# Moving the weight subtractions to GpSimd and the expert diagonals to VectorE in a two-layer hybrid decoder with retrieved experts

## The chip, the cores and the metric

One core of one Trainium2 chip runs the whole program. The metric is the device time of one execution in microseconds (us). The core has five engines that run their own queues and meet only at semaphores: TensorE (PE in the profile, its weight loads PEld), VectorE (DVE), ScalarE (ACT), GpSimd (POOL), and SyncE (SP), which here only issues transfers. Sixteen DMA engines move the data between HBM and SBUF.

## The reference

Two layers over 256 tokens of width 1024, all in float32. Cut to what matters:

```python
for i in range(2):
    proj = h @ w_in[i]              # one projection for three mixers: attention with
                                    # forget gates, multi-scale pooling, gated DeltaNet
    merged = sum(sigmoid(gate_n) * (branch_n @ w_branch[i, n]) for n in range(3))
    h = layer_norm(ALPHA * h + merged @ w_out[i])
    q  = h @ peer_wq[i]             # 8 heads, two halves of 128
    s1, s2 = q_half1 @ keys1, q_half2 @ keys2
    # per token and head: top 16 of s1, top 16 of s2, top 16 of their sums
    idx, wts = top16(top16(s1) + top16(s2)), softmax(top 16 scores)
    a   = gelu(einsum('thkd,td->thk', u_tab[idx], h)) * wts
    ffn = einsum('thk,thkd->td', a, v_tab[idx])
    h = layer_norm(ALPHA * h + ffn + sigmoid(h @ ple_gate[i]) * (p[i] @ ple_proj[i]))
```

Each token uses 8 x 16 = 128 experts of 16384; an expert is a row of u and a row of v, 1024 numbers each, kept side by side (8 KB).

## The kernel before

**Order of the work.** A list of steps (`steps()`, `STEPS`) is written out by hand, and every engine walks through the same list and does its part of each step: `("gdn", 0, 1)` is the second half of the first convolution group's projection, `("pg", c, b)` the gate projection for column half c and token block b, `("select", g)` the choice of the top 16 for expert head g, `("experts", b)` the expert stage of block b. So the place of a step in the list is its place in the queue of each engine that has a part in it. Each step that ends in PSUM has one of 6 banks in rotation.

**Projections.** The weights come in pieces of 128x1024 into a ring of 7 slots (`raw`), issued by SyncE as slots come free. A product in float32 precision is made of three faster ones (`mm3`, lines 520 to 524): a rounded part `w_hi`, made by ScalarE (line 834, a ring of 6), and the rest `w_lo = raw - w_hi`, which VectorE writes over the raw piece (line 1121, `split_lo`). Four pieces make a group, 48 matmuls of 512 columns or 96 of 256. `SPLIT_AT` says at which step ScalarE makes the next group's `w_hi`: at the first step of the group before. `LO_SPLIT_AT` does so for VectorE's subtractions, two pieces at the first step of the group before and two at its middle; for the group behind `("out", 1, ...)` all four stand at `("out", 1, 1)`, ahead of that step's residual add (line 1377) and of the layer norm `("ln1", 1)`. The first group of a layer has its own places: `("smallT",)` in layer 0, and `("ln2", 1)` for the next layer. GpSimd has, in the mixers, one subtraction for the small projection (line 458) and 16 masks in the triangular solve (line 465).

**Selection.** `select_head` on VectorE does 20 linked passes for one head of 128 tokens and then waits for the exponential of the top scores (`texp_ready`), which ScalarE makes at the step `("texp", g)`. Heads 0 and 1 of block 0 are selected ahead of the expert stage, the others in it, two heads ahead, a piece of the selection behind each dot product (`next(choose, None)`).

**Expert stage.** A row is one rank of one head for the 128 tokens of a block: GpSimd gathers 128 experts, 1 MB, into one of 8 slots (line 487); VectorE takes the dot product with h in place and its sum (line 1215); ScalarE applies Gelu (892), multiplies with the weight (895) and scales the identity to a diagonal 128x128 (898, four buffers); TensorE multiplies the diagonal with the v half into `acc` (567, two halves of 512 columns), and then the slot is free (`row_used`). 16 rows are a head, 8 heads a block, 2 blocks a layer, 512 rows in all. Slots 6 and 7 hold the transposed activations until the last projection, so they are gathered only behind `("pg", 1, 1)`. The last two heads of block 1 have no selection beside them; one of them has the layer norm of block 0. Behind the block VectorE adds `acc` to `base` (line 1182).

## Time and profile before

| what | value |
|---|---|
| median of 3 runs | 2176.3 us (2170.43 to 2177.09) |
| profiled execution | 2176.3 us, span 2174.5 us |
| PE busy | 1833.6 us (84%) |
| DVE busy | 1416.6 us (65%) |
| ACT busy | 1025.8 us (47%) |
| POOL busy | 760.4 us (35%) |
| mean granted TensorE clock | 0.967 |
| bytes read from HBM | 654.17 MB, 301 GB/s over the span |

The profiled execution's own time is 1.8 us over its span, from the first to the last instruction. Busy times are shares of the whole span and mix stages with different limits: in the first 450 us and again from 1085 to 1530 us the core does mixers and projections, between and behind these it does the experts. A row of a group gives the line, engine, operation and shapes, then the busy time with the mean of one in ns, then the idle time of the engine ahead of these instructions and what ended most of it.

### The profile page before, as it was taken

To read this page: it belongs to the slowest core of one execution; us is meant where nothing else is said; L and a number is where in the kernel's file an instruction comes from. 1 tells how busy PE (TensorE), PEld (TensorE's weight loads), DVE (VectorE), ACT (ScalarE), POOL (GpSimd) and SP (SyncE) were. 2 spreads that over 40 slices of the span, in tenths; PEclk is the share of its full clock that TensorE was granted. 3 is DMA by queue.
4 is the path that set the end of the run, shared out by engine and by line. 5 is a ranking of instruction groups with operands and counts; after the bars stand their busy time and mean duration, and the time that the engine had idled before them with its cause. 6 is when DMAs were issued, how large, how long until landed. Compare 5 with 4: busy or idle time off the path is not lost. (4 is left out here: it accounts for less than half of the span.)

```text
span 2174.5 us, 29162 instructions
## 1 busy us (share of the span) xinstructions
PE 1833.6 (84%) x7040; PEld 1080.4 (50%) x7040; DVE 1416.6 (65%) x3386; ACT 1025.8 (47%) x2321; POOL 760.4 (35%) x604
## 2 busy tenths in 40 slices
PE   8999998978778788788799999989787887888776
PEld 7987776932222222223288877769322322322222
DVE  5764465587777777776567535555877776877764
ACT  5743444444454444445347344544545544444443
POOL 0010000135555556665300100001466565565562
PEclk9999999999999999999989999999999999999999
DMA  7411444689999999999744124446799999999996
GB/s 258 143 60 60 153 137 146 221 351 427 428 427 428 427 426 428 428 427 428 330 139 146 46 78 136 140 161 242 289 427 428 428 427 427 427 428 427 428 427 292
DMA packets 105487, 656.28 MB, mean 302 GB/s; under 512 B 11712, under 2 KB 11840, under 8 KB 39232
## 3 DMA queue, kind: packets, MB, share of 16 engines
q0 software_dynamic: 74592, 542.36, 59.3%
q1 hardware_dynamic: 30816, 112.91, 15.5%
q8 instruction: 45, 0.74, 0.1%
q14 instruction: 34, 0.28, 0.0%
HBM read 654.17 MB, written 1.05 MB: 301 GB/s over the span
## 5 line engine op out<-in xcount | busy, mean ns | idle before, releaser
L567 PE MATMUL acc<-arena 128*128 128x512 f32 x1536 | 755.8, 622 | 239.3 <-ACT arena L898 238.4
L487 POOL DMA_INDIRECT arena<-experts_dram,stage x384 | 541.3, 1410 | 337.0 <-PE acc L567 228.1
L1215 DVE CUSTOM_DVE_ANT_0 arena<-arena,h 128x1024 f32<-128x1024 f32 x384 | 471.1, 1227 | 253.2 <-DMA arena<-experts_dram,stage 163.0
L567 PEld LDWEIGHTS acc<-arena 128*128 128x128 f32 x1536 | 270.2, 192 | 713.8 <-issue 712.9
L892 ACT ACTIVATE gel<-dots 128x1 f32<-128x1 f32 x512 | 103.1, 201 | 519.6 <-DVE dots L1215 519.0
L1121 DVE TENSOR_TENSOR raw_r<-raw,w_hi 128x1024 fp32r<-128x1024 f32 x200 | 236.6, 1221 | 148.0 <-ACT w_hi L834 146.8
L567 PE MATMUL acc<-hidden,arena 128*128 128x512 f32 x512 | 251.9, 627 | 27.2 <-ACT arena L898 25.8
L834 ACT ACTIVATE w_hi<-raw 128x1024 fp32r<-128x1024 f32 x200 | 202.8, 1053 | 126.6 <-DMA raw<-weights_dram 96.7
L898 ACT ACTIVATE arena<-cst,gw 128x128 f32<-128x128 f32 x512 | 205.6, 402 | 88.1 <-ACT gw L895 41.9
L487 POOL DMA_INDIRECT hidden<-experts_dram,stage x128 | 161.4, 1261 | 136.4 <-PE acc L567 101.4
L1215 DVE CUSTOM_DVE_ANT_0 hidden<-hidden,h 128x1024 f32<-128x1024 f32 x128 | 156.9, 1228 | 66.5 <-issue 39.5
L567 PEld LDWEIGHTS acc<-hidden,arena 128*128 128x128 f32 x512 | 98.5, 202 | 183.8 <-issue 183.7
L895 ACT ACTIVATE gw<-gel,wst 128x1 f32<-128x1 f32 x512 | 150.7, 294 | 47.5 <-ACT gel L892 0.4
L522 PE MATMUL psum<-w_hi,hidden_r 128*128 128x512 f32 x416 | 164.2, 395 | 3.5 <-DVE hidden_r L1259 3.5
L522 PE MATMUL psum<-hidden_r,w_hi 128*128 128x256 f32 x576 | 166.0, 288 | 0.0
L523 PE MATMUL psum<-hidden_r,w_hi 128*128 128x256 f32 x576 | 163.3, 283 | 0.0
L524 PE MATMUL psum<-hidden_r,raw_r 128*128 128x256 f32 x576 | 163.2, 283 | 0.0
L524 PE MATMUL psum<-w_hi,hidden_r 128*128 128x512 f32 x416 | 162.3, 390 | 0.0
L523 PE MATMUL psum<-raw_r,hidden_r 128*128 128x512 f32 x416 | 162.1, 390 | 0.0
L468 POOL DMA_DIRECT2D lnr<-lnrows_dram x2 | 1.2, 600 | 375.6 <-DVE h L1112 375.6
L465 POOL TENSOR_TENSOR arena<-arena,cst 128x512 f32<-128x512 f32 x16 | 20.0, 1269 | 310.9 <-PE psum L683 310.9
L522 PEld LDWEIGHTS psum<-hidden_r,w_hi 128*128 128x128 f32 x576 | 110.9, 192 | 1.4 <-issue 1.0
(248 smaller groups left out, 2241.7 us busy)
## 6 DMA issues: line engine op xcount, KB each, us to landing
raw<-weights_dram SPq DMA_DIRECT2D x208, 512.0 KB, 3.4
arena<-experts_dram,stage POOLq DMA_INDIRECT x384, 13.7
lnr<-lnrows_dram POOLq DMA_DIRECT2D x4, 1024.0 KB, 5.2
hidden<-experts_dram,stage POOLq DMA_INDIRECT x128, 13.7
cst<-consts_dram SPq DMA_DIRECT2D x1, 1640.0 KB, 15.1
par<-params_dram POOLq DMA_DIRECT2D x2, 616.0 KB, 10.5
h<-x_dram SPq DMA_DIRECT2D x2, 512.0 KB, 5.2
out_dram<-h SPq DMA_DIRECT2D x2, 512.0 KB, 5.3
```

What stands on the lines that cost most here:

```text
L465: nc.gpsimd.tensor_tensor(heads(Xm[:, b, :]), heads(lt[:, b, :]), each(lev(l + 1), GH), ALU.mult).then_inc(x_ready, 1)
L487: nc.gpsimd.indirect_dma_start(slots[i % RING][:, :], None, experts[:, :], bass.IndirectOffsetOnAxis(stage[:, i:i + 1], 0)).then_inc(slot_ ...
L522: mm(dst, left[0], right[0], start=start, stop=False)
L523: mm(dst, left[0], right[1], start=False, stop=False)
L524: return mm(dst, left[1], right[0], start=False, stop=stop)
L567: last = mm(acc[:, c * 512:(c + 1) * 512], diag[:, i % 4, :], slots[i % RING][:, D + c * 512:D + (c + 1) * 512], start=False, stop=ends)
L834: AC(w_hi[:, n % HIS, :], raw[:, raw_slot(L, piece), :], ACT.Copy).then_inc(w_hi_ready, 1)
L892: AC(gel[:, i:i + 1], dots[:, i:i + 1], ACT.Gelu).then_inc(dot_used, 1)
L895: link(AC(gw[:, i:i + 1], gel[:, i:i + 1], ACT.Copy, scale=wst[:, i:i + 1]), r if looped else None)
L898: AC(diag[:, i % 4, :], ident, ACT.Copy, scale=gw[:, i:i + 1]).then_inc(diag_ready, 1)
L1121: TT(w_lo[:, s, :], raw[:, s, :], w_hi[:, n % HIS, :].bitcast(F32), ALU.subtract).then_inc(w_lo_ready, 1)
L1215: nc.vector.tensor_tensor_reduce(slots[s][:, 0:D], slots[s][:, 0:D], h[:, b, :], 1.0, 0.0, ALU.mult, ALU.add, dots[:, i:i + 1]).then_inc(d ...
```

## The change

Four edits.

1. `w_lo` is made by GpSimd for all groups but one, at the step where ScalarE makes `w_hi` (`SPLIT_AT`, all four pieces together). The second pg group (`DVE_SPLIT`, 4 pieces a layer) stays on VectorE, at `("pg", 0, 0)`. The first group of the next layer is subtracted by GpSimd at `("ln2", 1)`. There are two semaphores in place of one.
2. The diagonals are made by VectorE with one tensor_scalar (identity times Gelu times weight), two rows behind the dot. ScalarE keeps the Gelu and the exponential. VectorE copies the head's 16 weights.
3. `("texp", 0)` moves behind `("wq", 3, 0)`.
4. `("select", 1)` moves from behind `("pg", 0, 1)` to behind `("wq", 3, 1)`; `("texp", 1)` stays behind `("pg", 0, 1)`.

```diff
-    s += [("select", 0), ("texp", 0), ("wq", 2, 0), ("wq", 2, 1), ("wq", 3, 0), ("wq", 3, 1)]
+    s += [("select", 0), ("wq", 2, 0), ("wq", 2, 1), ("wq", 3, 0), ("texp", 0), ("wq", 3, 1), ("select", 1)]
     s += [("sc", b, g) for g in range(2, 4) for b in range(2)]
-    s += [("pg", 0, 0), ("pg", 0, 1), ("select", 1), ("texp", 1), ("pg", 1, 0), ("pg", 1, 1)]
+    s += [("pg", 0, 0), ("pg", 0, 1), ("texp", 1), ("pg", 1, 0), ("pg", 1, 1)]
...
+DVE_SPLIT = GROUP_OF["pg", 1, 0]
...
@@ GpSimd
+            def split_lo(L, piece):
+                n, s = split_number(L, piece), raw_slot(L, piece)
+                pool.wait_ge(w_hi_ready, n + 1)
+                nc.gpsimd.tensor_tensor(w_lo[:, s, :], raw[:, s, :], w_hi[:, n % HIS, :].bitcast(F32), ALU.subtract).then_inc(w_lo_ready, 1)
...
+                    if SPLIT_AT.get(step) != DVE_SPLIT:
+                        for piece in split_at(L, step):
+                            split_lo(*piece)
...
@@ ScalarE, expert stage
-                            act.wait_ge(idx_ready, r + (g0 + 1))
-                            act.nop(nofuse=True)
-                            AC(wst[:, :], wts[:, bass.ds(r * TOPK + b * RANKS, TOPK)], ACT.Copy).then_inc(wts_staged, 1)
...
                                 act.wait_ge(dot_ready, r * TOPK + (n0 + i + 1))
                                 act.nop(nofuse=True)
-                                AC(gel[:, i:i + 1], dots[:, i:i + 1], ACT.Gelu).then_inc(dot_used, 1)
...
-                                link(AC(gw[:, i:i + 1], gel[:, i:i + 1], ACT.Copy, scale=wst[:, i:i + 1]), r if looped else None)
-                                act.wait_ge(row_used, r * TOPK + (n0 + i + RING - 3))
-                                act.nop(nofuse=True)
-                                AC(diag[:, i % 4, :], ident, ACT.Copy, scale=gw[:, i:i + 1]).then_inc(diag_ready, 1)
+                                AC(gel[:, i:i + 1], dots[:, i:i + 1], ACT.Gelu).then_inc(gelu_ready, 1)
...
@@ VectorE
-                    for piece in LO_SPLIT_AT.get(step, ()):
-                        split_lo(L, piece)
...
-                    if step == ("ln2", 1):
-                        for piece in first_group(L + 1):
+                    if SPLIT_AT.get(step) == DVE_SPLIT:
+                        for piece in split_at(L, step):
                             split_lo(*piece)
...
+                            dve.wait_ge(diag_ready, r * TOPK + (n0 + 1))
+                            dve.wait_ge(idx_ready, r + (g0 + 1))
+                            dve.nop(nofuse=True)
+                            CP(wst[:, :], wts[:, bass.ds(r * TOPK + b * RANKS, TOPK)]).then_inc(wts_staged, 1)
...
-                            for i in range(TOPK):
...
-                                dve.wait_ge(dot_used, r * TOPK + (n0 + i + 1))
...
+                            for i in range(TOPK + 2):
+                                if i < TOPK:
+                                    s = i % RING
+                                    dve.wait_ge(slot_in[s], r * 32 + (n0 // RING + i // RING + 1) * 16)
+                                    dve.nop(nofuse=True)
+                                    nc.vector.tensor_tensor_reduce(slots[s][:, 0:D], slots[s][:, 0:D], h[:, b, :], 1.0, 0.0, ALU.mult, ALU.add, dots[:, i:i + 1]).then_inc(dot_ready, 1)
+                                    next(choose, None)
+                                if i >= 2:
+                                    j = i - 2
...
+                                    dve.wait_ge(gelu_ready, r * TOPK + (n0 + j + 1))
+                                    dve.wait_ge(row_used, r * TOPK + (n0 + j + RING - 3))
+                                    dve.nop(nofuse=True)
+                                    TS(diag[:, j % 4, :], ident, gel[:, j:j + 1], wst[:, j:j + 1], ALU.mult, ALU.mult).then_inc(diag_ready, 1)
```

What stands in VectorE's queue at the end of select(1), in layer 0. Before, the selection's last steps are followed by the second pg group's passes over `base` (lines 1383, 1384), and then by the expert loop:

```order
L1088 TENSOR_REDUCE arena<-arena 128x16 [waits dve_step]
L1090 TENSOR_SCALAR idxu<-arena 128x16 [waits dve_step]
L1094 TENSOR_REDUCE tsum<-arena 128x1 [waits texp_ready]
L1095 RECIPROCAL trec<-tsum 128x1 [waits dve_step]
L1096 TENSOR_SCALAR wts<-arena,trec 128x16 [waits dve_step]
L1383 TENSOR_TENSOR arena<-arena 128x512 [waits bank_drained3,bank_drained4]
L1384 SCALAR_TENSOR_TENSOR arena<-h,arena 128x512 [waits dve_step]
```

After, the four subtractions of the second pg group and all eight passes over `base` stand behind the wait for `texp_ready` (line 1078 of the changed kernel is line 1094 here, 1105 is 1121, 1374 is 1383):

```order
L1072 TENSOR_REDUCE arena<-arena 128x16 [waits dve_step]
L1074 TENSOR_SCALAR idxu<-arena 128x16 [waits dve_step]
L1078 TENSOR_REDUCE tsum<-arena 128x1 [waits texp_ready]
L1079 RECIPROCAL trec<-tsum 128x1 [waits dve_step]
L1080 TENSOR_SCALAR wts<-arena,trec 128x16 [waits dve_step]
L1105 TENSOR_TENSOR raw_r<-raw,w_hi 128x1024 [waits w_hi_ready] x4
L1374 TENSOR_TENSOR arena<-arena 128x512 [waits bank_drained2]
L1375 SCALAR_TENSOR_TENSOR arena<-h,arena 128x512 [waits dve_step]
```

The exponential that they wait for has not moved on ScalarE against the pg drains. There the changed kernel has, in layer 0, the last `w_hi` of the second pg group (line 833), the drains of the first pg group (996), the exponential (873), and the drains of the second:

```order
L833 ACTIVATE w_hi<-raw 128x1024 [waits piece_used,piece_in5]
L996 ACT_TABLE_LOAD
L996 ACTIVATE arena<-psum 128x512 [waits bank_filled2]
L996 ACTIVATE arena<-psum 128x512 [waits bank_filled3]
L873 ACT_TABLE_LOAD
L873 ACTIVATE arena<-arena 128x16 [waits top_ready]
L996 ACT_TABLE_LOAD
L996 ACTIVATE arena<-psum 128x512 [waits bank_filled4]
```

In the expert loop, one row of VectorE before (a piece of the selection, line 1054, then the next dot):

```order
L1054 MAX arena<-arena 128x8 x2
L1033 REGISTER_ALU
L1212 REGISTER_ALU [waits dve_step]
L1215 ISA arena,dots<-arena,h 128x1024 [waits dot_used,slot_in4]
L1215 ISA dots 128x1
```

and after (1038 is 1054, 1198 is 1215; 1207 is the new diagonal):

```order
L1038 MAX arena<-arena 128x8 x2
L1017 REGISTER_ALU
L1204 REGISTER_ALU [waits dve_step]
L1205 REGISTER_ALU [waits gelu_ready]
L1207 TENSOR_SCALAR arena<-cst,gel,wst 128x128 [waits row_used]
L1198 ISA arena,dots<-arena,h 128x1024 [waits slot_in4]
L1198 ISA dots 128x1
```

The diagonal comes between a piece of the selection and the next dot, with a wait of its own for Gelu and for the slot's row; the dot has lost the wait on `dot_used`.

## Rows read from the trace of the kernel before

**Rows 1.** The span in 40 equal slices, what DMA moved.
```profile
GB/s 258 143 60 60 153 137 146 221 351 427 428 427 428 427 426 428 428 427 428 330 139 146 46 78 136 140 161 242 289 427 428 428 427 427 427 428 427 428 427 292
```

**Rows 2.** Stretches: length, busy of PE, PEld, DVE, ACT, POOL; clock, DMA share, GB/s.
```profile
12.00:124.00 112.00, 109.64 (x779) 101.17 (x778) 83.00 (x157) 75.19 (x103) 0.00 (x0) 1.00 0.50 176
354.00:363.00 9.00, 0.64 (x4) 0.51 (x4) 7.04 (x11) 4.12 (x8) 0.33 (x1) 0.71 0.17 58
466.00:766.00 300.00, 237.72 (x494) 87.82 (x493) 216.64 (x611) 151.64 (x414) 170.77 (x140) 0.98 1.01 426
```

**Rows 3.** Group of the page: the subtractions on VectorE.
```profile
L1121 DVE TENSOR_TENSOR raw_r<-raw,w_hi 128x1024 fp32r<-128x1024 f32 x200 | 236.6, 1221 | 148.0 <-ACT w_hi L834 146.8
```

**Rows 4.** Groups of GpSimd over the whole span: two sizes of tensor_tensor.
```profile
L465 POOL TENSOR_TENSOR arena<-arena,cst 128x512 f32<-128x512 f32 x16 | 20.0, 1269 | 310.9 <-PE psum L683 310.9
L458 POOL TENSOR_TENSOR w_small<-par,w_small 128x128 fp32r<-128x128 f32 x2 | 0.9, 465 | 6.0 <-ACT w_small L844 6.0
```

**Rows 5.** Timelines at layer 0's expert start: start, duration, instruction, idle ahead.
```profile
431.96 0.39 PE L522 MATMUL psum<-w_hi,hidden_r 128*128 128x512 f32 x1
...
434.11 1.28 ACT L875 ACT_TABLE_LOAD   x1
...
442.85 1.88 PE L560 MATMUL acc<-cst 128*128 128x512 f32 x4
...
451.97 1.23 DVE L1215 CUSTOM_DVE_ANT_0 arena<-arena,h 128x1024 f32<-128x1024 f32 x1
...
455.92 12.64 PE L567 MATMUL acc<-arena 128*128 128x512 f32 x24 [11.19 <-ACT arena L898]
...
460.85 1.64 POOL L487 DMA_INDIRECT arena<-experts_dram,stage  x1 [0.77 <-POOL stage L484]
```

**Rows 6.** Timelines of VectorE and TensorE around layer 0's second layer norm.
```profile
350.28 4.63 DVE L1121 TENSOR_TENSOR raw_r<-raw,w_hi 128x1024 fp32r<-128x1024 f32 x4
354.82 0.68 DVE L1377 SCALAR_TENSOR_TENSOR arena<-h,psum 128x512 f32<-128x512 f32 x1
...
362.52 1.94 PE L603 MATMUL psum<-cst,h 128*128 128x128 f32 x8 [8.36 <-DVE h L1112]
```

**Rows 7.** GpSimd's timeline; VectorE's dots start at 691.70 and 694.17.
```profile
691.94 1.83 POOL L487 DMA_INDIRECT arena<-experts_dram,stage  x1 [0.77 <-POOL stage L484]
694.07 0.95 POOL L487 DMA_INDIRECT arena<-experts_dram,stage  x1 [0.30 <-issue]
```

**Rows 8.** Timelines of VectorE and GpSimd between layer 0's two blocks.
```profile
761.51 1.23 DVE L1215 CUSTOM_DVE_ANT_0 hidden<-hidden,h 128x1024 f32<-128x1024 f32 x1 [0.90 <-issue]
...
768.22 1.23 DVE L1215 CUSTOM_DVE_ANT_0 arena<-arena,h 128x1024 f32<-128x1024 f32 x1 [0.43 <-DVE arena L1182]
...
774.69 0.97 POOL L487 DMA_INDIRECT arena<-experts_dram,stage  x1 [0.77 <-POOL stage L484]
```

**Rows 9.** All gathers, from issue to landing.
```profile
DMA to landing us min/median/max: 5.3/13.7/18.7
```

**Rows 10.** VectorE's timeline at the end of the last block.
```profile
2158.70 1.23 DVE L1215 CUSTOM_DVE_ANT_0 hidden<-hidden,h 128x1024 f32<-128x1024 f32 x1 [1.19 <-issue]
...
2163.33 1.28 DVE L1182 TENSOR_TENSOR arena<-arena,acc 128x512 f32<-128x512 f32 x2 [3.39 <-issue]
```

**Rows 11.** Groups of VectorE by shape: tensor_scalar with pointer scalars; fused passes.
```profile
L1242 DVE SCALAR_TENSOR_TENSOR arena<-arena,par 128x256 f32<-128x256 f32 x72 | 31.7, 482 | 1.3
L1242 DVE TENSOR_SCALAR arena<-arena,par 128x256 f32<-128x256 f32 x24 | 7.4, 349 | 8.1 <-ACT arena L972 8.1
L1096 DVE TENSOR_SCALAR wts<-arena,trec 128x16 f32 x28 | 6.5, 234 | 5.0 <-DVE trec L1095 5.0
L1108 DVE TENSOR_SCALAR arena<-arena,mv,rstd 128x1024 f32<-128x1024 f32 x8 | 6.5, 812 | 14.3 <-ACT rstd L826 14.3
```

**Rows 12.** VectorE's timeline in the first head of layer 1's block 1.
```profile
1850.14 1.23 DVE L1215 CUSTOM_DVE_ANT_0 arena<-arena,h 128x1024 f32<-128x1024 f32 x1 [0.43 <-DVE arena L1182]
...
1882.63 1.22 DVE L1215 CUSTOM_DVE_ANT_0 hidden<-hidden,h 128x1024 f32<-128x1024 f32 x1
```

62 lines of the change are left out of this document (21 added, 41 removed).

## The prediction

> **What bounds the kernel now.** I read the slices of the span first. In two stretches, together somewhat more than half of the span, the DMA engines are full and move 427 GB/s [rows 1]. The table of stretches says what these are [rows 2]: from 466 to 766 us (the first half of layer 0's expert stage) DMA stands at 1.01 while TensorE is at 237.72 of 300 and VectorE at 216.64 of 300; from 12 to 124 us (projections) DMA is at half and TensorE is busy 109.64 of 112. So the projections are bound by TensorE, the expert stage by the gathers. One gathered row is 128 x 8 KB = 1.049 MB, at 427 GB/s 2.455 us; 16 rows are a "head", 39.3 us, and there are 32 heads. Every engine that spends less than 2.455 us on a row is hidden there. What is left are the seams: where the gathers start (once a layer), where one block of 128 tokens hands over to the next, where a block ends, and the layer norm before the key projections. The terms stand at these seams.
>
> **Subtractions (w_lo) from VectorE to GpSimd.** 200 of them, 1221 ns each, 236.6 us of VectorE [rows 3]; 192 move, 8 stay (the last projection group of each layer). GpSimd's price for 128x1024 isn't in the trace. It does the same kind of work on 128x512 in 1269 and on 128x128 in 465 ns [rows 4]: 2.09 ns a column, so 2.34 us. A group of four pieces then takes 9.4 us there, and TensorE needs 10.9 us for a group (431.96 to 442.85 [rows 5]). It fits, at 86% of GpSimd, with a ring of seven pieces to run ahead in. GpSimd has nothing else to do there but 16 masks.
> Where VectorE gains: in the projections TensorE hardly waits, so most of the 236 us is worth nothing. One place counts. At the second layer norm four subtractions (350.28, 4.63 us) stand ahead of the residual add of block 1 (354.82), and TensorE sits idle 8.36 us until 362.52 for what follows [rows 6]. Without them the add starts at about 350.3, when the first norm ends: 4.5 us, in each layer. Bounds: at most 4.5 plus 2.7 for the lower clock behind that gap (0.71 on the mean of 9 us is 2.6 us of full clock not granted [rows 2]); at least 2.2, if one GpSimd instruction of 2.34 us is in the way of the norm's passes. I take 4: **-8 us** for both layers.
> Where it may lose: during the convolutions VectorE passes over two SBUF operands while GpSimd subtracts. The trace shows such a conflict between other pairs: a descriptor instruction of GpSimd that starts just behind a dot takes 1.83 us, one that starts just before a dot 0.95 [rows 7]. Six tensor_scalar and eighteen fused passes come to 6.7 us per group of convolution (12 tiles of a layer in three groups, 349 and 482 ns each); with 9.4 of GpSimd that makes 16.1 in the 13 us that such a group lasts. Three groups a layer, 3 us each, less some 5 us of run-ahead: 0 to 9 us, taken 2 a layer: **+4**.
>
> **The start of the experts.** select(1) now stands ahead of the score steps on VectorE, but its last part waits for the exponential texp(1), and that stands on ScalarE behind both drains of the first pg group. The four subtractions of the second pg group, which stay on VectorE, are queued behind it. TensorE's first group ends at 431.96, and the second starts at once now [rows 5]. After the change: ScalarE drains until 434.1, loads a table 1.28 (434.11) and does the exponential 0.22, VectorE's three small steps take 0.6, the first subtraction 1.2: TensorE starts at 437.5, a stall of 5.4 us. Its group ends at 448.4; two drains and VectorE's four passes over base add 3.6, the new copy of the weights 0.5: the first dot at 452.5, as against 451.97 now, when select(1) (12 us) was what kept VectorE. So the earlier selection buys nothing, for the stall eats it.
> Then the new order of a row. The diagonal of row i comes from VectorE behind dot i+2. Now the first dot starts at 451.97, TensorE takes row 0 at 455.92, and the first gather that needs a freed slot is issued at 460.85 [rows 5], 8.9 us behind the dot. With two more dots and their selection steps ahead of the first diagonal (dot pitches 2.35 and 2.1, third dot 1.15, step 0.7, wait 0.35) TensorE starts 6.9 behind the dot and not 3.95: the gather is issued at 464.5, 3.65 later. The stall also drops TensorE's clock (in the stretch around the 8.4 us gap at 354 the granted clock is 0.71 on the mean, so part of it at the lower of the two levels, 1.2 GHz [rows 2]); I put 2.5 us on that, and 0.4 on heavy rows in the refill. **+6.5 a layer, +13.** Bounds: 3.5 and 10.
>
> **Between the blocks.** Dot 127 of a block starts at 761.51, the first dot of the next at 768.22, the next gather that needs a slot is issued at 774.69 [rows 8]. Gathers are FIFO at 2.455: row 7 of the next block lands near 781.1, and a gather needs at least 5.3 from issue to landing [rows 9], so 778.2 would have done: 3.5 us to spare. After: three diagonals stand behind the last dot, so TensorE still has three rows (1.72 us each) where it had about two, the base add moves to 769.2, the first dot to 771.5, the first diagonal comes behind the third dot (778.2), the gather at 781.6. The spare is gone and 3.4 is lost, 0.5 with the heavy rows behind it: **+8** for two such seams; 0 to 12.
>
> **The end of a block.** In the last block the last dot starts at 2158.70 and the sum is read at 2163.33 [rows 10]; one row of TensorE lies between. After, rows 125 to 127 run behind the last dot: start at 2160.3, 3 x 1.72 + 0.16, so read at 2165.6: +2.3. (1.72 is a row back to back; the six rows of the restart took 12.64 [rows 5], part of it at the lower clock.) At the end of layer 0 the four subtractions (4.6 us) that stood there on VectorE leave, which hides 1.0 of it: +1.3. **+4.** Bounds 0 and 6.
>
> **The steady rows.** Per row ScalarE loses its scaling and its diagonal, which were hidden. VectorE gains a tensor_scalar of 128x128 with two pointer scalars. From 16 columns with one pointer (234 ns) and 256 with one (349) comes 288 for 128; 1024 with two take 812 [rows 11], some 60 to 90 above the line: 0.35 us, 0.26 from start to start, as neighbours overlap by 0.08 (four of 1.22 in 4.63). When nothing is missing VectorE does a head in 33.7 now: 15 pitches from 1850.14 to 1882.63 and one more of 1.15 without anything between [rows 12]; the fixed wait ahead of each dot is in it. New: 16 x 0.26 = 4.2, and 1.2 for the copy of the weights and the diagonals at the end of a head, which nothing overlaps. 39.1, against 39.3 from DMA. So it just fits, by 0.2 us. A slot is held 4.9 us longer, but of the 13.7 us that a gather waits now only 5.3 are needed [rows 9]. Bounds on VectorE's head: 38.2 (a diagonal as cheap as 16 columns, the waits run ahead) and 42.5 (a diagonal of 0.45, near the fused pass, and a second wait of 0.1 a row). 28 heads have a selection, so 0 to +90 us; taken nearest to the sum, with ripple: **+4**.
>
> **Sum.** -8 + 4 + 13 + 8 + 4 + 4 = +25. The profiled execution took 2176.3 (span 2174.5 and 1.8 around it), which is also the median of the runs shown: **2201 us**.
>
> **A page's rule.** GpSimd's long instruction behind a dot [rows 7] is what the Trainium skill, SBUF — State Buffer, SBUF: two separate sides, describes: VectorE with two SBUF inputs and a GpSimd instruction that reads SBUF take turns for whole instructions, whoever starts first. The rows show GpSimd waiting; that VectorE waits as long for a subtraction of 2.34 us no run here shows. If it does, the convolutions and the norms pay, and that is the third case below.
>
> **The rivals.**
> - *VectorE becomes the bound of the expert stage.* For it: 39.1 against 39.3, with a duration that no row shows. Against it: waits of the sequencer run ahead during a dot. At 1.5 us over DMA's head: 28 x 1.5 = 42 in place of 4, so 2239; at 3 us 2281. Chance 0.25.
> - *Turns at the shared port starve TensorE in the projections.* GpSimd at 86% and VectorE's passes in turn: if each of the six convolution groups loses its full 3 us and the norms gain nothing, +14 and +8 on top: 2223. Seen as TensorE waiting for raw_r. Chance 0.12.
> - *The relief of VectorE wins (faster).* One mechanism: TensorE's gaps at the norms close by 4.5 and its clock stays up, 7.2 a layer, and a deferred diagonal costs nothing since the ring refills in time. It decides once the seams together cost under 8 us: 2176 - 14 + 4 = 2166. Against it: the start has no spare at all, as DMA is idle there. Chance 0.07.
> - *The two cancel*, seams cheaper by half and norms at their most: within 0.3%. Chance 0.06.
> - The forecast: 0.50.
>
> **How the numbers follow.** 0.3% (6.5 us) is about what a measurement of this kernel can tell from no change. Slower: 0.50 + 0.25 + 0.12, less a little for a forecast case that ends low: 0.85. Same 0.08, faster 0.07. The likeliest case has its own range from 2188 to 2214. The range of 8 in 10 reaches down to 2184, over the low end of that case, and up to 2250, which takes in the port case and most of VectorE as the bound.
>
> **What would show each step.** TensorE idle some 5 us ahead of the second pg group in each layer, released by VectorE's subtraction; the gap at the second norm 4 us instead of 8.4; the first dot near where it was and the next gather after it 12 us and not 9 later; DMA below 1 for 3 to 4 us behind each first block; heads of 39.3 us from dot to dot with waits for DMA nearly gone. Heads above 39.5 would show VectorE as the bound; subtractions on GpSimd above 2.4 us, or fused passes above 0.5, the port. No stall at the second pg group, or seams unchanged, would make the sum wrong.

## The result: 3.0% slower, and where the profile after puts it

The changed kernel takes 2239.1 us (median of 4 runs, 2237.63 to 2242.73) against 2174.0 of the kernel before (4 runs taken beside them). The ratio is 1.0303, with a 95% interval of [1.0279, 1.0326]. It is formed from the mean times and gives +66 us (the medians alone differ by 65), where the forecast was +25. The time lies in the stated range and on the stated side, but 2201 was the likeliest value and it missed by 38 us.

From the page of the changed kernel, whose span is 2237.3 us: what DMA moved in the 40 slices, and the two groups of instructions that the change made.

```profile
GB/s 258 114 76 39 151 141 123 228 326 428 427 428 427 420 385 420 427 428 420 294 130 116 76 45 152 143 132 256 255 427 428 428 427 416 381 428 427 421 416 272
...
L445 POOL TENSOR_TENSOR raw_r<-raw,w_hi 128x1024 fp32r<-128x1024 f32 x192 | 468.4, 2469 | 291.0 <-ACT w_hi L833 290.8
L1207 DVE TENSOR_SCALAR arena<-cst,gel,wst 128x128 f32<-128x128 f32 x512 | 184.7, 368 | 91.9 <-ACT gel L883 22.6
```

A stretch of layer 0's expert stage after the change (start:end, length, busy of PE, PEld, DVE, ACT, POOL; clock, DMA share, GB/s):

```profile
540.00:760.00 220.00, 173.76 (x359) 65.21 (x357) 185.34 (x562) 41.13 (x112) 121.88 (x101) 0.97 1.01 426
```

DMA is as full as before (426 GB/s and a share of 1.01, as in [rows 2]), though VectorE is now busy 185 of 220 us. So the steady rows lost nothing. The GB/s row shows losses around them: 114, 76 and 39 in the projections where [rows 1] has 143, 60 and 60, and 385 and 381 in the slices of the block seams, where it has 426 and 427.

Laying the landmarks of the two traces side by side (TensorE's group starts and the dots at the head of each expert head, after minus before) splits the 62.8 us between the two profiles' spans. The last column is read from such differences, and its figures for the projections are good to some 5 us (see the experiments):

| step of the forecast | forecast | in the trace |
|---|---|---|
| second layer norm, both layers | -8 | -2.2 (1.2 and 1.0) |
| projections beside GpSimd | +4 | +15.8 and +9.2 |
| starts of the experts | +13 | +3.6 and +5.0 |
| seams between blocks | +8 | +6.8 and +7.5 |
| ends of the last blocks | +4 | +11.8 and +5.4 |
| steady heads | +4 | 0 (39.25 a head, before and after) |

Not every head is steady. In the last heads of each layer the dots fall another 1.2 us (layer 0) and 3.0 us (layer 1) behind; the table has this under the ends, and its cause stays open.

**Projections.** GpSimd, VectorE and ScalarE at the first convolution of layer 0, after:

```profile
35.54 9.55 POOL L445 TENSOR_TENSOR raw_r<-raw,w_hi 128x1024 fp32r<-128x1024 f32 x4 [3.06 <-ACT w_hi L833]
38.82 4.02 DVE L1233 TENSOR_SCALAR arena<-arena,par 128x256 f32<-128x256 f32 x2 [3.38 <-ACT arena L956]
42.87 4.73 DVE L1233 SCALAR_TENSOR_TENSOR arena<-arena,par 128x256 f32<-128x256 f32 x6
47.52 0.61 DVE L1233 TENSOR_SCALAR arena<-arena,par 128x256 f32<-128x256 f32 x2
...
50.92 1.06 ACT L1004 ACTIVATE arena<-arena 128x1024 f32<-128x1024 f32 x1 [8.99 <-DVE arena L1233]
```

And the same place before:

```profile
36.16 0.62 DVE L1242 TENSOR_SCALAR arena<-arena,par 128x256 f32<-128x256 f32 x2 [2.14 <-ACT arena L972]
36.81 2.71 DVE L1242 SCALAR_TENSOR_TENSOR arena<-arena,par 128x256 f32<-128x256 f32 x6
45.10 1.06 ACT L1020 ACTIVATE arena<-arena 128x1024 f32<-128x1024 f32 x1 [3.43 <-DVE arena L1242]
```

Two tensor_scalar passes take 4.02 us instead of 0.62, the six fused passes behind them 4.73 instead of 2.71. GpSimd's row of four subtractions starts at 35.54 and ends at 45.09; from there on VectorE is at its old speed (0.61 again). So 5.4 us go to waiting. They matter because ScalarE applies the activation to the result (L1004, idle 8.99 ahead of it) and only behind that, in its queue, makes the next group's `w_hi`, for which GpSimd waits, for which TensorE waits. The views of the conv lines show it over the span, after and before (duration min/median/max in ns, and who waited):

```profile
L1233 DVE TENSOR_SCALAR arena<-arena,par x24: 347/375/2486, 38.8 to 1202.3; 128x256 f32<-128x256 f32 x24
...
  ACT arena L1004: 55.5, 6
```

```profile
L1242 DVE TENSOR_SCALAR arena<-arena,par x24: 344/348/355, 36.2 to 1157.3; 128x256 f32<-128x256 f32 x24
...
  ACT arena L1020: 33.9, 6
```

A second place is the masks of the triangular solve, VectorE passes over two SBUF operands. The same pass after, and before, when nothing ran on GpSimd:

```profile
132.48 2.89 DVE L1305 TENSOR_TENSOR arena<-arena,cst 128x512 f32<-128x512 f32 x1
```

```profile
122.52 0.68 DVE L1314 TENSOR_TENSOR arena<-arena,cst 128x512 f32<-128x512 f32 x1
```

What TensorE waited for in layer 0's first 165 us after the change (us in total, times, longest), and the granted clock of the stretch of the convolutions (0.91, where 51.5 to 80 us had 1.00 before):

```profile
PE psum L523 <- POOL raw_r L445: 6.4, 2, 4.1
PE psum L673 <- DVE arena L1305: 2.5, 1, 2.5
...
54.30:91.00 36.70, 29.24 (x173) 26.17 (x172) 25.75 (x42) 16.10 (x22) 18.94 (x8) 0.91 0.36 115
```

Before, neither wait was there. The three convolutions of layer 0 cost TensorE 12 us in all: 8 of standing still, mostly for GpSimd's subtractions, and the rest at a lower granted clock behind these gaps; the mask adds 2.7. Over both layers TensorE waits three times, 11.0 us, for GpSimd's first subtraction of a group. That piece takes 2.35 us where VectorE took 1.22, so some 3.4 of the 11.0 are GpSimd's own slowness, by this estimate, and the rest is the late `w_hi`.

**The layer norm.** Two passes of 1.23 and 1.22 us became 3.27 and 3.25, and the gap of 8.36 us [rows 6] only shrank to 6.82. Before:

```profile
349.14 1.23 DVE L1112 TENSOR_TENSOR h<-arena,lnr 128x1024 f32<-128x1024 f32 x1
```

and after:

```profile
365.00 3.27 DVE L1096 TENSOR_TENSOR h<-arena,lnr 128x1024 f32<-128x1024 f32 x1
373.37 3.25 DVE L1094 TENSOR_TENSOR arena<-arena,lnr 128x1024 f32<-128x1024 f32 x1
378.01 1.94 PE L604 MATMUL psum<-cst,h 128*128 128x128 f32 x8 [6.82 <-DVE h L1096]
```

**The start of the experts**, the answer to [rows 5]:

```profile
450.97 0.17 DVE L1078 TENSOR_REDUCE tsum<-arena 128x1 f32<-128x16 f32 x1 [6.73 <-ACT arena L873]
451.51 4.62 DVE L1105 TENSOR_TENSOR raw_r<-raw,w_hi 128x1024 fp32r<-128x1024 f32 x4
452.88 0.76 PE L523 MATMUL psum<-w_hi,hidden_r 128*128 128x512 f32 x1 [6.11 <-DVE raw_r L1105]
468.29 1.23 DVE L1198 CUSTOM_DVE_ANT_0 arena<-arena,h 128x1024 f32<-128x1024 f32 x1
480.03 0.96 POOL L486 DMA_INDIRECT arena<-experts_dram,stage  x1 [0.77 <-POOL stage L483]
```

VectorE waits 6.73 us for the exponential and TensorE 6.11 us for the subtractions behind it, as foretold (5.4). The first matmuls behind the stall take 0.63 us where they took 0.39, at a granted clock of 0.60 from 452 to 458 us:

```profile
452.00:458.00 6.00, 5.12 (x14) 4.08 (x15) 5.97 (x7) 0.17 (x1) 0.00 (x0) 0.60 1.03 426
```

The group lasts 12.9 us instead of 10.9. The gather behind the first dot comes 11.7 us after it, where it was 8.9.

**The seam**, the answer to [rows 8]:

```profile
780.04 1.23 DVE L1198 CUSTOM_DVE_ANT_0 hidden<-hidden,h 128x1024 f32<-128x1024 f32 x1 [0.22 <-DMA hidden<-experts_dram,stage]
789.48 1.23 DVE L1198 CUSTOM_DVE_ANT_0 arena<-arena,h 128x1024 f32<-128x1024 f32 x1
801.21 0.96 POOL L486 DMA_INDIRECT arena<-experts_dram,stage  x1 [0.77 <-POOL stage L483]
```

The dots are 9.44 apart (6.71 before) and the gather comes 11.7 behind the second (6.5 before).

**The end of layer 0.** Here stands the row that no step of the forecast had:

```profile
1092.97 0.94 POOL L486 DMA_INDIRECT hidden<-experts_dram,stage  x1 [1.52 <-PE acc L568]
1093.94 9.22 POOL L445 TENSOR_TENSOR raw_r<-raw,w_hi 128x1024 fp32r<-128x1024 f32 x4
1093.48 10.78 DVE L1198 CUSTOM_DVE_ANT_0 arena<-arena,h 128x1024 f32<-128x1024 f32 x1 [0.93 <-DMA arena<-experts_dram,stage]
```

One dot lasts 10.78 us. It started while GpSimd's last gather was being issued and ended 1.1 us after the fourth of four subtractions.

### The profile page after: what moved, and what is told of

It is laid out like the page before. It is cut to its first block, busy times and chain, and to the rows that moved or that the text cites. A ratio compares the mean times of both kernels' runs of the same rounds, so it can differ in the third digit from the quotient of the medians.

```text
span 2237.3 us, 27307 instructions
## 1 busy us (share of the span) xinstructions
PE 1852.7 (83%) x7040; PEld 1095.2 (49%) x7040; DVE 1455.1 (65%) x3738; ACT 647.9 (29%) x1249; POOL 1168.8 (52%) x796
## 4 chain that ended last, share of the span: by engine, by line
PE 38%; DMA 25%; DVE 18%; issue 13%; ACT 4%; POOL 1%; DVEq 1%; POOLq 0%; ACTq 0%; SPq 0%
DMA arena<-experts_dram,stage 22%; PE acc L568 10%; PE psum L523 6%; PE psum L525 6%; PE psum L524 6%; DVE arena L1198 4%; DVE arena L1233 3%; DMA hidden<-experts_dram,stage 1%; DVE arena L1207 1%; ACT w_hi L833 1%; DVE arena L1068 1%; DVE arena L1070 1%; DMA raw<-weights_dram 1%; DVE arena L1072 1%; PE psum L684 1%
## 5 line engine op out<-in xcount | busy, mean ns | idle before, releaser
L568 PE MATMUL acc<-arena 128*128 128x512 f32 x1536 | 774.2, 640 | 246.7 <-DVE arena L1207 245.1
L486 POOL DMA_INDIRECT arena<-experts_dram,stage x384 | 498.9, 1299 | 337.6 <-PE acc L568 256.8
L568 PEld LDWEIGHTS acc<-arena 128*128 128x128 f32 x1536 | 284.4, 201 | 737.0 <-issue 737.0
L445 POOL TENSOR_TENSOR raw_r<-raw,w_hi 128x1024 fp32r<-128x1024 f32 x192 | 468.4, 2469 | 291.0 <-ACT w_hi L833 290.8
L1198 DVE CUSTOM_DVE_ANT_0 arena<-arena,h 128x1024 f32<-128x1024 f32 x384 | 480.5, 1251 | 83.5 <-DMA arena<-experts_dram,stage 75.8
L568 PE MATMUL acc<-hidden,arena 128*128 128x512 f32 x512 | 240.7, 603 | 34.7 <-DVE arena L1207 32.8
L1207 DVE TENSOR_SCALAR arena<-cst,gel,wst 128x128 f32<-128x128 f32 x512 | 184.7, 368 | 91.9 <-ACT gel L883 22.6
L1198 DVE CUSTOM_DVE_ANT_0 hidden<-hidden,h 128x1024 f32<-128x1024 f32 x128 | 156.2, 1221 | 16.9 <-DMA hidden<-experts_dram,stage 16.8
L523 PEld LDWEIGHTS psum<-hidden_r,w_hi 128*128 128x128 f32 x576 | 111.2, 193 | 3.5 <-issue 3.1
L483 POOL COPY stage<-idxu 128x8 uint32 x64 | 17.9, 279 | 180.6 <-PE acc L568 176.3
L524 PEld LDWEIGHTS psum<-hidden_r,w_hi 128*128 128x128 f32 x576 | 111.2, 193 | 0.5 <-issue 0.5
L525 PEld LDWEIGHTS psum<-hidden_r,raw_r 128*128 128x128 f32 x576 | 111.2, 193 | 0.0
```

The lines of the kernel that those rows point to most:

```text
L445: nc.gpsimd.tensor_tensor(w_lo[:, s, :], raw[:, s, :], w_hi[:, n % HIS, :].bitcast(F32), ALU.subtract).then_inc(w_lo_ready, 1)
L486: nc.gpsimd.indirect_dma_start(slots[i % RING][:, :], None, experts[:, :], bass.IndirectOffsetOnAxis(stage[:, i:i + 1], 0)).then_inc(slot_ ...
L523: mm(dst, left[0], right[0], start=start, stop=False)
L524: mm(dst, left[0], right[1], start=False, stop=False)
L525: return mm(dst, left[1], right[0], start=False, stop=stop)
L568: last = mm(acc[:, c * 512:(c + 1) * 512], diag[:, i % 4, :], slots[i % RING][:, D + c * 512:D + (c + 1) * 512], start=False, stop=ends)
```

## The experiments

All carry their text as it was written before they ran. Ratios are against the kernel before on the same chip, in us by 2175. One profiled execution can differ from another by up to some 5 us in layer 0's projections where the code is the same (`diag_only` is 4.6 us ahead of the kernel before when it reaches its first edited step), so the ratios decide on sums and the profiles on places.

**First: one edit at a time.** `lo_only` takes the hunks of edit 1 and no other:

```diff
+DVE_SPLIT = GROUP_OF["pg", 1, 0]
...
+                    if SPLIT_AT.get(step) != DVE_SPLIT:
+                        for piece in split_at(L, step):
+                            split_lo(*piece)     # GpSimd
```

> The kernel before with edit 1 alone: the subtractions on GpSimd, diagonals on ScalarE and the order of steps as before. Theory P (the port): a VectorE instruction with two SBUF inputs, or a tensor_scalar of 256 columns or more out of SBUF, stands still while a GpSimd subtraction runs, so each convolution group loses some 5 us on VectorE, ScalarE's next w_hi comes later by that, and TensorE starves there. In the changed kernel the projections lost 14.7 us in layer 0 and 8.1 in layer 1, and one dot at the end of layer 0 took 10.8 us in place of 1.2. Nothing of this needs the diagonals, so here: +14 and +8 in the projections, +5 at the end of layer 0 (9.6 less the four subtractions of 4.6 that left VectorE): 2174 + 27 = 2201. Rival G (GpSimd is only slow: 2.47 us in place of 1.22 a piece, TensorE waits for the pieces, VectorE's own passes keep 0.35 and 0.48): the loss shows at all groups with tight input alike and VectorE's passes are not longer. Rival D (the loss came from the diagonals and the later start of everything): 2174 less 8 for the norms, 2166.

Measured: 2198.0 us, ratio 1.0102 [1.0083, 1.0122], +22 us. Its projections lose 16.8 us in layer 0 and 11.2 in layer 1, VectorE's tensor_scalar passes of the convolution reach 2.49 us, and ScalarE waits 56.0 us for them (33.9 before). D falls, and so does G as the whole cause, since VectorE's passes are longer; its share is the 1.1 us a wait estimated above. The blocked dot does not repeat here in that form. GpSimd and VectorE at the end of layer 0:

```profile
1077.71 12.47 POOL L446 TENSOR_TENSOR raw_r<-raw,w_hi 128x1024 fp32r<-128x1024 f32 x4
1079.36 2.07 DVE L1212 CUSTOM_DVE_ANT_0 arena<-arena,h 128x1024 f32<-128x1024 f32 x1 [1.21 <-issue]
...
1087.92 3.35 DVE L1212 CUSTOM_DVE_ANT_0 arena<-arena,h 128x1024 f32<-128x1024 f32 x1
```

Four subtractions take 12.47 us instead of 9.22 and four dots 2.07 to 3.35 instead of 1.23: they take turns, and the loss is 2 us, not 5.

`diag_only` takes the hunks of edit 2 alone:

```diff
+                            for i in range(TOPK + 2):
...
+                                    TS(diag[:, j % 4, :], ident, gel[:, j:j + 1], wst[:, j:j + 1], ALU.mult, ALU.mult)
```

> The kernel before with edit 2 alone: diagonals on VectorE, two rows behind the dot; subtractions on VectorE and the order of steps as before. Theory P: the diagonals cost only at the seams, since heads stayed at 39.25 us. In the changed kernel the two starts, two block seams and two ends, without the stall at the second pg group and without the blocked dot, make about 3 + 3 + 7 + 7.5 + 2 + 5 = 27: 2201. Then lo_only and diag_only together with 3 to 8 for the order of steps give the whole +65. Rival D (steady rows suffer as well when VectorE also has its subtractions at the end of layer 0): heads above 39.3. Rival F (the seams of the forecast: 3.65, 4, 1.3 to 2.3 each): 2174 + 20 = 2194.

Measured: 2202.2 us, ratio 1.0132 [1.0112, 1.0151], +29 us. Heads in the middle of a block stay between 39.2 and 39.3; the profile has +2.8 and +4.3 at the starts, +4.9 and +7.9 at the seams, +2.4 and +3.7 at the ends. D falls; F is too low, above all in the seams.

`order_only` moves select(1) alone:

```diff
-... ("wq", 3, 0), ("wq", 3, 1)]
+... ("wq", 3, 0), ("wq", 3, 1), ("select", 1)]
-    s += [("pg", 0, 0), ("pg", 0, 1), ("select", 1), ("texp", 1), ("pg", 1, 0), ("pg", 1, 1)]
+    s += [("pg", 0, 0), ("pg", 0, 1), ("texp", 1), ("pg", 1, 0), ("pg", 1, 1)]
```

> The kernel before with select(1) alone moved ahead of the score steps (texp(0) stays where it was, as VectorE's subtractions would otherwise wait on each other in a ring); texp(1) stays behind the pg drains. Theory P: TensorE stands still 5 to 6 us ahead of the second pg group of each layer, as in the changed kernel (6.3 and 6.1), and the first dot is 1 to 3 us later per layer: 2174 + 4 = 2178, range 2174 to 2182. Rival O (the order gains, since select(1) no longer stands between the last pass over base and the first dot): the first dot earlier by several us, 2166.

Measured: 2180.8 us, ratio 1.0025 [1.0013, 1.0036], +5 us. TensorE stands still 6.2 and 6.1 us and gets back 4.8 and 3.4 of it at the first dots, which no longer wait for the selection. Edit 3 had no run of its own.

By the ratios the parts make 22 + 29 + 5 = 56 of the 66. The other 10 appear only when they are together; `end_dve` below has most of them.

**Second: is it the port?** `dummy_sub` leaves the kernel before as it is and adds, on GpSimd, work that nobody needs:

```diff
+                    if kind in ("pool", "gdn", "z"):
+                        for piece in split_at(L, step):
+                            pool.wait_ge(w_hi_ready, split_number(*piece) + 1)
...
+                            nc.gpsimd.tensor_tensor(spare[made[0] % 4], cst[:, 0:1024], cst[:, 1024:2048], ALU.subtract).then_inc(spare_used, 1)
```

> The kernel before, all its work where it was, and beside it 20 subtractions of 128x1024 a layer on GpSimd whose results nobody uses (constants minus constants into a free stretch of SBUF), each released when ScalarE has made the w_hi of a piece of the groups from gdn0 to fq. Nothing depends on them but a wait long past. Theory P: VectorE's convolution passes stand still as in the changed kernel (a tensor_scalar of 256 columns 1.5 to 2.5 us in place of 0.35, the first fused pass 2.5 in place of 0.48), about 5 us for each of three convolutions, and more, since VectorE's own subtractions with two SBUF inputs collide as well; +12 to +20 a layer: 2174 + 30 = 2204. Rival G (GpSimd's lateness is the whole cost): nothing waits for these, 2174.

`dummy_set` has `nc.gpsimd.memset(spare[made[0] % 4], 0.0)` in its place:

> The same as dummy_sub with a memset of 128x1024 in place of each subtraction: GpSimd busy at the same places, but nothing read. Theory P in the form that the reading of SBUF is what shuts VectorE out: 2174, passes at 0.35 and 0.48. Rival W (any GpSimd instruction that uses its port, writing too, shuts VectorE out): passes longer by the length of a memset, some +5 to +15 us a layer by its length.

Measured: 2239.3 us with the subtractions, ratio 1.0304 [1.0288, 1.0319], and 2172.0 with the memsets, 0.9995 [0.9983, 1.0006]. VectorE and GpSimd at the first convolution of layer 0, first beside the subtractions:

```profile
38.46 4.55 DVE L1131 TENSOR_TENSOR raw_r<-raw,w_hi 128x1024 fp32r<-128x1024 f32 x2
42.94 4.92 DVE L1252 TENSOR_SCALAR arena<-arena,par 128x256 f32<-128x256 f32 x2
38.51 11.55 POOL L463 TENSOR_TENSOR arena<-cst 128x1024 f32<-128x1024 f32 x4 [3.27 <-ACT w_hi L843]
```

then beside the memsets, with their group:

```profile
35.20 0.89 DVE L1252 TENSOR_SCALAR arena<-arena,par 128x256 f32<-128x256 f32 x2 [2.01 <-ACT arena L981]
36.13 2.71 DVE L1252 SCALAR_TENSOR_TENSOR arena<-arena,par 128x256 f32<-128x256 f32 x6
...
L463 POOL MEMSET arena<- 128x1024 f32 x40 | 38.0, 954 | 113.0 <-ACT w_hi L843 113.0
```

The 40 idle subtractions cost 66 us, where 30 were expected, with no result of theirs used (the one wait on them was long past): two passes take 4.92 us, and VectorE's own two subtractions 4.55 instead of 2.35. That this is also the cost of the whole change is chance, for the path is another one. Here the subtractions that TensorE needs are VectorE's, which now wait too, and TensorE waits for these in layer 0:

```profile
PE psum L531 <- DVE raw_r L1131: 22.9, 6, 7.6
```

So `dummy_sub` shows that a GpSimd subtraction shuts VectorE out; what this costs in the changed kernel it doesn't show.

At the first convolution the memsets are mostly over, and the fused passes stay at 2.71. The sharper test stands just ahead of it, where two subtractions of VectorE with two SBUF inputs lie over three memsets:

```profile
30.83 2.36 DVE L1131 TENSOR_TENSOR raw_r<-raw,w_hi 128x1024 fp32r<-128x1024 f32 x2
30.85 2.85 POOL L463 MEMSET arena<- 128x1024 f32 x3 [4.42 <-ACT w_hi L843]
```

They take their usual time. Over the trace 28 of VectorE's subtractions overlap a memset and none takes more than 1.23 us; in `dummy_sub` 28 overlap a GpSimd subtraction and 19 of them take 3.3 us or more. The tensor_scalar passes, which have one SBUF input of 256 columns, do feel a memset: the six that overlap one take 0.64 us instead of 0.35. So the GpSimd subtraction, which reads SBUF, shuts out both kinds of pass, and the memset, which only writes, leaves those with two inputs alone.

`conv_dve` is `lo_only` with five groups back on VectorE, 20 pieces a layer; GpSimd keeps the rest:

```diff
+ON_DVE = {GROUP_OF[s] for s in (("gdn", 0, 0), ("gdn", 1, 0), ("gdn", 2, 0), ("z", 0), ("fq", 0), ("pg", 1, 0))}
```

> The kernel with edit 1 alone (lo_only), but with five of the groups, gdn0, gdn1, gdn2, z and fq, back on VectorE where they stood before; GpSimd does the other 42 or so pieces of a group list that holds no convolution beside it. lo_only stood 24 us behind the kernel before in its profile: +16.8 and +11.2 in the projections, of which -6 came back at the first dots, +2 at the end of layer 0. Theory P: the loss was VectorE's convolution passes standing still beside GpSimd, so it goes: 2198 - 22 = 2176, range 2172 to 2181. Rival G (GpSimd at 2.4 us a piece is late wherever it is used): a third of the loss stays away at most, 2190.

Measured: 2189.1 us, ratio 1.0062 [1.0048, 1.0076], +14 us, and not +1. Theory P holds at its place: the convolutions of layer 0, which cost 12 us in the changed kernel, cost TensorE less than 1, and the passes are at 0.62 and 2.71. (Up to the experts layer 0 is only 0.1 us behind, instead of 16.8; but a mask still costs 2.7 in it, and executions differ by up to 5 there.) The figure of rival G comes out for another reason: a dot of 9.94 us at the end of layer 0, blocked by four subtractions again, costs 6.8 us up to the next layer's first group, and another 3.8 are lost in layer 1 around the solve, whose masks meet GpSimd as in the changed kernel. Keeping the convolutions free is not enough.

`end_dve` is the changed kernel with the first group of the next layer back on VectorE:

```diff
-                        for piece in first_group(L + 1):      # GpSimd, at ln2 1
-                            split_lo(*piece)
+                    if step == ("ln2", 1):                    # VectorE
+                        for piece in first_group(L + 1):
+                            split_lo(*piece)
```

> The changed kernel with one group of four subtractions a layer, the first of the next layer, back on VectorE behind the last diagonals; GpSimd does the rest. In the changed kernel GpSimd started these four at 1093.94 behind its last gather, and the dot that started at 1093.48 lasted 10.78 us, until they were all done. Theory P: the dot is 1.22 again, and four subtractions of 4.6 us on VectorE lie where it waits for the last rows: -8 to -9.5: 2239 - 9 = 2230. Rival T (VectorE was held by something else, as the gathers' tail): 2239.

Measured: 2230.9 us, ratio 1.0260 [1.0240, 1.0279] against 1.0303, -9 us, as expected. With both intervals this can be anything from 3 to 16; in the profiles the end of layer 0 is 9.9 us shorter. No dot there exceeds 1.23, and the four subtractions fit between the last diagonals and the sum, on VectorE:

```profile
1106.62 4.62 DVE L1104 TENSOR_TENSOR raw_r<-raw,w_hi 128x1024 fp32r<-128x1024 f32 x4
1111.82 1.28 DVE L1163 TENSOR_TENSOR arena<-arena,acc 128x512 f32<-128x512 f32 x2 [0.57 <-issue]
```

The 9 us and the parts (56) come to 65, less the 2 us of `lo_only`'s own end, which both hold: 63 of 66. The intervals of these runs are wider than what is missing.

**Third: how late the diagonal is.** `defer1` is the changed kernel with one line of distance less:

```diff
-                            for i in range(TOPK + 2):
+                            for i in range(TOPK + 1):
-                                if i >= 2:
-                                    j = i - 2
+                                if i >= 1:
+                                    j = i - 1
```

> The changed kernel with the diagonal one row behind the dot in place of two. Theory S (seams are paid by how late the first diagonal and thus the first freed slot comes): first gather after a start and after a block seam 2 to 2.5 us earlier, ends 1 to 2 us shorter: -2.3 x 4 - 3 = -12, 2227. Rival B (VectorE then waits for Gelu behind each dot, 0.3 us and more a row, so that VectorE's head exceeds 39.25): heads of 41 or more, 2239 + 40.

Measured: 2218.8 us, ratio 1.0207 [1.0188, 1.0226], -21 us against the changed kernel, where 12 was expected. Heads are 39.2 to 39.3, so rival B falls. The gather comes 9.8 us behind the first dot of a start (11.7 with two rows) and 9.6 behind that of a seam (11.7); the seams cost 2.1 and 1.3 where they cost 6.8 and 7.5. In layer 0 the seam's gather is 8.0 us late with two rows and 4.3 with one, for 6.8 and 2.1 us lost. This fits a reserve of 1 to 2 us beyond which lateness costs in full (in layer 1, 6.4 and 1.9 us late for 7.5 and 1.3 lost, the reserve is smaller). Of the 21 us the seams give 11 and the starts 2, where 4.6 was expected of each pair, and the ends with the last heads 8, where 3 was expected.

**Fourth: how long a row of subtractions holds VectorE.** `port_stat` is the kernel before with four idle subtractions behind the twelfth gather of every head:

```diff
+                                if i == 11:
+                                    for k in range(4):
...
+                                        nc.gpsimd.tensor_tensor(spare[k % 2], cst[:, 0:1024], cst[:, 1024:2048], ALU.subtract).then_inc(spare_used, 1)
```

> The kernel before with four idle subtractions of 128x1024 on GpSimd (constants minus constants into SBUF that is free in the expert stage) behind the twelfth gather of every head, 32 times. The question left open is how long a dot waits beside a row of them: in the changed kernel one dot waited for all four (10.78 us; again 10.80 with the diagonal one row behind the dot, and 9.94 with five groups back on VectorE), but with edit 1 alone dots and subtractions took turns (dots of 2.07, 2.92, 3.35, 3.35). Theory T (who starts to wait decides: a dot that begins more than 1 us behind the start of a subtraction gets the next turn, one that begins ahead of the first or in its first 0.4 us waits for the whole row): both kinds show, split at that boundary. Rival U (a row of waits in front of the subtractions, or VectorE's queue, decides): no such boundary. As for time, either way gathers come 10 us late once a head, of which 8 are spare: heads longer than 39.3 by 0 to 8 us.

Measured: 2355.3 us, one run, so heads are 5.6 us longer on the mean. There are 32 rows of four. In 11 of them the two engines take turns, in 21 VectorE gets nothing for the whole row: 16 times a pass of 5 columns in the selection (9.84 or 9.85 us, where fourteen such small passes take 1.15 undisturbed), 5 times a dot (9.94 to 10.52). One of each kind, VectorE and GpSimd:

```profile
556.38 1.22 DVE L1223 CUSTOM_DVE_ANT_0 hidden<-hidden,h 128x1024 f32<-128x1024 f32 x1 [0.32 <-DVE arena L1076]
558.48 2.42 DVE L1223 CUSTOM_DVE_ANT_0 hidden<-hidden,h 128x1024 f32<-128x1024 f32 x1 [0.74 <-DMA hidden<-experts_dram,stage]
...
557.25 12.42 POOL L497 TENSOR_TENSOR arena<-cst 128x1024 f32<-128x1024 f32 x4
```

```profile
2310.71 9.94 DVE L1223 CUSTOM_DVE_ANT_0 hidden<-hidden,h 128x1024 f32<-128x1024 f32 x1 [1.20 <-issue]
2308.62 1.70 POOL L489 DMA_INDIRECT arena<-experts_dram,stage  x1 [0.79 <-PE acc L575]
2310.34 9.22 POOL L497 TENSOR_TENSOR arena<-cst 128x1024 f32<-128x1024 f32 x4
```

In all 11 rows with turns a dot was under way when the first subtraction began (556.38 and 1.22 reaches into 557.25), which then itself took 2.5 to 2.75 us (2.35 undisturbed). In all 21 others none was: the VectorE instruction had begun to wait behind the gather's descriptor instruction or came within the first 0.4 us of the row. So the boundary that theory T named isn't one of time: one dot that came 0.24 us into a row got its turn, as an earlier dot had been under way. The dots of the changed kernel, `defer1` and `conv_dve` (10.78, 10.80, 9.94) are of the second kind, 0.46 and 0.48 us ahead of the row and 0.37 into it. Those of `lo_only` are of the first: as its row began at 1077.71 a dot was under way, from 1076.92 to 1078.15.

**Fifth: two parts worth keeping.** `norm_gap` closes the norm's gap without GpSimd:

```diff
-                    for piece in LO_SPLIT_AT.get(step, ()):
-                        split_lo(L, piece)
+                    if step != ("out", 1, 1):
+                        for piece in LO_SPLIT_AT.get(step, ()):
+                            split_lo(L, piece)
+                    if step == ("pp", 1, 1):
+                        for piece in LO_SPLIT_AT["out", 1, 1][2:]:
+                            split_lo(L, piece)
...
+                            if b == 1 and k == 1:     # between the variance and rstd
+                                for piece in LO_SPLIT_AT["out", 1, 1][:2]:
+                                    split_lo(L, piece)
```

> The kernel before, with nothing on GpSimd: the four subtractions that stood ahead of block 1's residual add at the second layer norm go elsewhere on VectorE, two into the 1.8 us in which it waits for rstd, two behind the norm. The forecast took 4 us a layer for this; in the changed kernel only 1.2 came, by theory P since two norm passes of 1.22 took 3.26 beside GpSimd. Theory P: here the gap of 8.4 us goes to about 4, -4 to -5 a layer: 2165. Rival N (the gain is not there at all: what follows waits for the moved subtractions or for weights): 2174.

Measured: 2169.4 us, ratio 0.9973 [0.996, 0.9986], -6 us, 3 a layer, where 4 to 5 was expected; the interval reaches from 1.5 to 4.4 a layer. TensorE's gap is 5.29 us:

```profile
356.25 1.94 PE L603 MATMUL psum<-cst,h 128*128 128x128 f32 x8 [5.29 <-DVE h L1112]
```

The two subtractions inside the norm are not free: they take 2.35 us where VectorE waited 1.8, and the pass behind them starts 3.4 us after the variance and not 1.9.

`order_fix` mends edit 4:

```diff
-... ("wq", 3, 0), ("wq", 3, 1)]
+... ("wq", 3, 0), ("wq", 3, 1), ("select", 1)]
-    s += [("pg", 0, 0), ("pg", 0, 1), ("select", 1), ("texp", 1), ("pg", 1, 0), ("pg", 1, 1)]
+    s += [("texp", 1), ("pg", 0, 0), ("pg", 0, 1), ("pg", 1, 0), ("pg", 1, 1)]
```

> The kernel before with select(1) behind the fourth wq group as in edit 4, and with texp(1) on ScalarE ahead of the pg drains (behind the w_hi of the second pg group's neighbours), so that the last part of select(1) has its exponential at 422 and not at 434. Theory Q (the stall at the second pg group is the place of texp(1) alone, and select(1) is what holds the first dot now): no stall of 6.2 us, the last pass over base at 447.5 and not 451.9, first dot 4 to 4.5 us earlier in each layer: 2174 - 8.5 = 2165.5. Rival: ScalarE stands 2.4 us before the w_hi of the second pg group, so TensorE waits there for 1 to 2 us: -5 in all, 2169.

Measured: 2158.3 us, ratio 0.9926 [0.9912, 0.9939], -16 us; in the profile layer 0's first dot is 6.6 us earlier and layer 1's gains another 5.9. ScalarE's exponential and VectorE's first dot:

```profile
424.13 0.22 ACT L875 ACTIVATE arena<-arena 128x16 f32<-128x16 f32 x1 [2.10 <-DVE arena L1079]
445.33 1.23 DVE L1215 CUSTOM_DVE_ANT_0 arena<-arena,h 128x1024 f32<-128x1024 f32 x1
```

No stall, and the first dot at 445.33 instead of 451.97 [rows 5]. The expectation of 4 to 4.5 a layer forgot that ScalarE's drains of the last group had waited too, behind the exponential of the selection. The profile shows 12.5 us in all, just below the interval of 13 to 19 for the ratio.

> norm_gap and order_fix together, nothing on GpSimd, diagonals on ScalarE. By the sum of -7 for the first (measured) and -8.5 for the second: 2159, range 2155 to 2165. If the first dots are gated by something else once select(1) is away, 2165.

`best` has both edits: 2155.7 us, ratio 0.9912 [0.9897, 0.9927], -19 us. It is the fastest of all, though its interval overlaps that of `order_fix` alone, so the second edit's part in it is not told apart.

## Why the prediction was wrong, point by point

**Edit 1, where it may lose: the step that failed.** The forecast saw the conflict and made it +4: 6.7 us of VectorE passes and 9.4 of GpSimd in 13 us, less 5 of run-ahead. The sum of the busy times was about right, the assumption of run-ahead was not. `w_hi` stands on ScalarE behind the activation of the convolution's result, so GpSimd can't start early, and each us that VectorE waits goes around the ring ScalarE, GpSimd, TensorE. It also looked at the convolutions alone; masks, norm passes and dots meet GpSimd too. In the place of +4 the trace has +25. The three convolutions of layer 0 cost 12 us, 4 each, where the busy times gave 3 each before run-ahead was taken off. `dummy_sub` and `dummy_set` show that VectorE stands still beside a GpSimd instruction that reads SBUF, `conv_dve` that without such meetings the convolutions cost next to nothing, and `lo_only` the price of edit 1 alone, +22. The count of passes in the forecast was wrong as well, though its time was not: [rows 11] has 24 and 72 passes in six groups, so four tensor_scalar and twelve fused ones a group and not six and eighteen, and these take 0.62 + 2.71 twice, the 6.7 us that it used.

**Edit 1, where VectorE gains.** -8 was -2.2. The mechanism was right, the norm had waited for the four subtractions; but GpSimd took the same port from two of the norm's passes, 2.0 us each. Without GpSimd `norm_gap` got 3 us a layer, though with two subtractions still inside the norm, which delayed it by 1.5; so whether 4 were to be had with none there is not shown.

**The ends: the second step that failed.** +4 was +17.2. The list of edits said that GpSimd subtracts the next layer's first group behind its last gather; the forecast priced it at nothing since it only counted what left VectorE. It cost 9 us by `end_dve`. The rest is mostly late diagonals, 2.4 and 3.7 in `diag_only` for 1.3 and 2.3. In layer 1 of the changed kernel 3.0 of the 5.4 us are lost ahead of the last dot and 2.5 behind it, so that the end itself had the size of the forecast.

**The starts.** The stall at the second pg group was right in place, cause and size (6.1 for 5.4), and so was the gather 3.65 us later behind the first dot (2.9). The clock's cost showed too, 2.0 us for 2.5: the group behind the stall lasts 12.9 us and not 10.9. The sum was too high all the same, +8.6 for +13. In layer 0 the stall and the slow group put TensorE 8.3 us back, but the first dot comes only 1.7 us later, as it no longer waits for the selection; the forecast had let the clock delay the experts in full behind a dot that it put 0.5 us later. And of 4.5 us by which the first late gather is then behind, 3.6 are lost.

**The seams.** +8 was +14.3. The order was right (first dot 2.7 later behind the last, for 3.3), but the next gather came 5.3 us later behind that dot where 3.6 was forecast, and the reserve was smaller than the 3.5 us assumed, 1.2 in layer 0 and nothing in layer 1.

**The steady rows.** A diagonal of 368 ns on the mean (346 the median) for the 350 forecast, heads of 39.25: right, and in the steady heads it cost nothing in place of +4. The rival *VectorE becomes the bound* had named 2239, the time that came, for a reason that the heads refute. *Turns at the shared port* was the right rival in kind, and too small: it put 22 on the forecast, where projections (21 more than stated), norms (6) and the blocked dot (9) make 36. `defer1` showed that VectorE even has room for the diagonal one row behind the dot.

**The page's rule.** The traces show VectorE standing still for whole subtractions (2.49 us for a pass of 0.35), and a memset not shutting out its passes with two SBUF inputs (1.22 us as ever). By the Trainium skill, SBUF — State Buffer, SBUF: two separate sides, a VectorE instruction with two SBUF inputs and a GpSimd instruction that reads SBUF exclude each other, and one in a two-port mode and any GpSimd instruction do, whoever starts first holding the port for the whole instruction. The trace agrees for two inputs; whether the tensor_scalar passes, which a memset made 0.3 us longer, are in such a mode no run shows. Where the page speaks of one whole instruction, 21 of 32 rows here show VectorE held over four of them; the measurement decides. The prediction put the long descriptor instruction of [rows 7] under the same rule; no run tested that. It let the rule price the convolutions and the norms, and not the masks or the dots.

**Open.** Why VectorE gets no turn between the subtractions when it came to wait ahead of the row or in its first 0.4 us was not found.

## What to carry to other kernels

Before work moves from VectorE to GpSimd, list every VectorE instruction that reads two SBUF operands, or scales one out of SBUF, within the time GpSimd will be busy reading SBUF, and price each on a critical ring at one whole GpSimd instruction, and at a whole row of them where these stand queued back to back. An engine that is hidden in the sum of its busy times can still sit in a ring of waits; look at what is queued behind its consumer. And when an exponential, a copy or a drain feeds a queue that TensorE depends on, its place in the other engine's queue is worth as much as the work: two small reorderings gave 19 us here, and taking 227 us of subtractions (192 of 200) off VectorE cost 22.
